# A mixture-of-experts layer: result rows by an indirect transfer that leaves out untaken slots, the table cleared in attention

## The diff under test

The 32 first blocks are no longer written by ScalarE's two plain stores each. GpSimd issues one indirect transfer for each, which writes the 128 half rows of the result tile to row numbers held in a column of `row_at`; a half row of a slot that no token took gets a number past the end of the table and is left out. VectorE works the numbers out once, in turn 0, from the experts' counts. Rows of the first blocks that are not written would hold what was in memory before, so GpSimd clears the whole of their table, 2048 rows, early in attention, by four transfers from a tile of zeros with one bank (512 floats) per partition. Further blocks are stored as before.

```diff
--- before
+++ after
+        zeros = st.sb("zeros", [P, BANK])
+        zeroed, cleared = st.sem("zeroed"), st.sem("cleared")
...
             cut_high(1, Q, 0, EARLY)
+            signal(pool, pool.memset(zeros[:], 0.0), zeroed, 1)
+            rows = clear_rows.rearrange("(q r) (b n) -> q (r b) n", q=P, n=BANK)
+            PART = rows.shape[1] // 4
+            for i in range(4):
+                pool.dma_start(rows[:, i * PART:(i + 1) * PART, :],
+                               zeros[:].unsqueeze(1).to_broadcast([P, PART, BANK])).then_inc(cleared, 16)
             with pool.Fori(0, heads - 2) as h:
                 head(h, 2)
             head(heads - 2, 1)
             head(heads - 1, 0)
+            pool.wait_ge(cleared, 16 * 4)
...
+            do.go(pool.iota(R["expert_row"][:], [[2 * SLOTS, E]], base=-2, channel_multiplier=0, **kw))
...
+        half, place, lead = (st.sb(n, [P, 1]) for n in ("half", "place", "lead"))
+        beyond, row_f = st.sb("beyond", [P, E]), st.sb("row_f", [P, E])
+        row_at = st.sb("row_at", [P, E], I32)
...
+        def stored_before(i, extra):
+
+            return i * 32 - E * 16 if extra else i * 16
...
                 if not first:
-                    act.wait_ge(sem["stored"], i * 32)
-                signal(act, act.activation(y[:, 1, :], ps[:, 5, :], ACT.Copy), sem["y_kept_s"], i + 1)
+                    act.wait_ge(sem["stored"], stored_before(i, extra))
+                ins = act.activation(y[:, 1, :], ps[:, 5, :], ACT.Copy)
+                if not extra:
+                    ins.then_inc(sem["y_kept_s"], 1)
+                    return
+                signal(act, ins, sem["y_kept_s"], i + 1)
                 act.wait_ge(sem["y_kept_v"], i + 1)
                 for c in range(2):
...
             n_items = act.value_load(R["n_items"][0:1, 0:1], min_val=0, max_val=ITEMS)
-            wait_apart(act, sem["stored"], (n_items + E) * 32)
+            wait_apart(act, sem["stored"], n_items * 32 + E * 16)
+
+        @block.gpsimd
+        def _(pool):
+            halves = y_dram.rearrange("s (c n) -> (s c) n", c=2)
+            pool.wait_ge(sem["rows_ready"], 1)
+            for i in range(E):
+                pool.wait_ge(sem["y_kept_v"], i + 1)
+                pool.wait_ge(sem["y_kept_s"], i + 1)
+                pool.indirect_dma_start(out=halves, out_offset=bass.IndirectOffsetOnAxis(ap=row_at[:, i:i + 1], axis=0),
+                                        in_=y[:].rearrange("p b n -> p (b n)"), in_offset=None,
+                                        bounds_check=halves.shape[0] - 1, oob_is_err=False
+                                        ).then_inc(sem["stored"], 16)
...
+            def number_rows():
+                do = Chain(v, sem["row_steps"])
+                do(v.tensor_scalar(half[:], R["own_index"][:], SLOTS + 0.5, None, ALU.is_gt))
+                do(v.scalar_tensor_tensor(place[:], half[:], -float(SLOTS), R["own_index"][:], ALU.mult, ALU.add))
+                do(v.scalar_tensor_tensor(lead[:], place[:], 2.0, half[:], ALU.mult, ALU.add))
+                do(v.tensor_scalar(beyond[:], R["count"][:], place[:, 0:1], None, ALU.is_lt))
+                do(v.scalar_tensor_tensor(row_f[:], beyond[:], float(BEYOND), R["expert_row"][:], ALU.mult, ALU.add))
+                v.tensor_scalar(row_at[:], row_f[:], lead[:, 0:1], None, ALU.add).then_inc(sem["rows_ready"], 1)
...
                     choose(1)
+                    number_rows()
                     number_items()
...
-                    v.wait_ge(sem["stored"], i * 32)
+                    v.wait_ge(sem["stored"], stored_before(i, extra))
...
                         attention(nc, C, norm_parts, head_w, v_rows, sb_q_g, sb_k_g, sb_out_g, mixed_dram, SB // P,
+                                  clear_rows=y_dram[0:E * SLOTS, :], mix=
                                   mix_w)
```

More of the change, by code:

```diff
@@ L478, in ahead, with attention @@
             self.load(sp, 0, n)
-def attention(nc, C, norm_parts, weights, v_rows, q_gain, k_gain, out_gain, mixed_dram, heads, mix):
+def attention(nc, C, norm_parts, weights, v_rows, q_gain, k_gain, out_gain, mixed_dram, heads, mix, clear_rows):
     norm_h, norm_l = norm_parts
@@ L1916, in route @@
         slot_f, over, order, take, slot_at = (R[n] for n in ("slot_f", "over", "order", "take", "slot_no"))
-        count = st.sb("count", [P, E])
+        count = R["count"]
         ones_row = st.sb("ones_row", [P, NB * E])
@@ L2038, in _ @@
             do.wait()
+BEYOND = 1 << 20
 class ExpertWeights:
@@ L2086, in experts @@
         y = st.sb("y", [P, 2, BANK])
+        half, place, lead = (st.sb(n, [P, 1]) for n in ("half", "place", "lead"))
+        beyond, row_f = st.sb("beyond", [P, E]), st.sb("row_f", [P, E])
+        row_at = st.sb("row_at", [P, E], I32)
         ps = st.psum()
         sem = {n: st.sem(n) for n in ("gain_in", "take_steps", "take", "gathered", "x_in", "x_turned", "items_ready",
-                                      "item_steps", "item_ready", "item_turned",
-                                      "x_scaled", "up_used", "up_done",
+                                      "item_steps", "item_ready", "item_turned", "rows_ready",
+                                      "x_scaled", "up_used", "up_done", "row_steps",
                                       "sigmoid", "gated", "hidden", "hid_turned", "hid_kept", "down_used",
@@ L2105, in turns @@
                         expert = eng.value_load(R["item_expert"][0:1, ds(i, 1)], min_val=0, max_val=E - 1)
-                        turn(i + E, expert, (i + E) * SLOTS, False)
+                        turn(i + E, expert, (i + E) * SLOTS, False, True)
                     eng.nop()
@@ L2115, in _, with turn @@
             ahead(sp)
-            def turn(i, expert, row, first):
+            def turn(i, expert, row, first, extra=False):
                 if first:
@@ L2724, in layer @@
              "own_index": hold(keep, "own_index", [P, 1]),
+             "count": hold(keep, "count", [P, E]), "expert_row": hold(keep, "expert_row", [P, E]),
              "n_items": hold(keep, "n_items", [P, 1], I32),
```

## The program it belongs to

```python
def reference(x, p, ...):                       # x: 512 tokens x 2048
    xn = rms_norm(x, ln1_g)
    proj = xn @ w_in
    sb = stick_breaking_attention(q, k, v)      # 8 heads of 128
    rw = rwkv7_time_mix(u, ...)                 # 16 heads of 64
    x = x + concatenate([sb, rw]) @ w_out
    hn = rms_norm(x, ln2_g)
    x = x + hier_moe(hn, ...)                   # 32 experts, 2048 -> 2 x 512 -> 2048
    gate = sigmoid(rms_norm(x) @ ple_gate)
    return x + rms_norm((p @ ple_proj) * gate, ple_norm_g)

def hier_moe(h, ...):                           # top-1 group of 4, then top-2 of its 8 experts
    ...
    y_pad = lax.map(expert_block, ...)          # (silu(x @ gate) * (x @ up)) @ w_down[e]
    y = y_pad[dest] * w_sorted[:, None]
    return segment_sum(y, tok_sorted)           # every token adds the rows of its two experts
```

## Where the time went without the edit

| | before |
|---|---|
| time, median of 3 (range) | 2587.08 us (2586.63 to 2588.45) |
| profiled execution: its time, its span | 2590.87 us, 2589.1 us |
| TensorE busy | 2390.8 us, 92% of the span |
| VectorE, ScalarE, GpSimd busy | 922.8, 737.5, 404.8 us |
| granted TensorE clock, mean | 0.974 |
| HBM read, written | 546.56 MB, 30.93 MB |
| result stores, 64 of 256 KB, median to landing | 6.8 us |
| expert stage | about 1370 to 2350 us of the span |

### Its profile

How to read it: one execution, slowest core, us unless ns; L and a number is a source line. 1 busy time by engine, 2 the same in 40 slices (tenths; PEclk the granted TensorE clock), 3 DMA queues, 4 the chain that set the end, 5 groups by cost and what they waited for, 6 DMA issues and landing times. The chain is left out here.

```text
span 2589.1 us, 39798 instructions
## 1 busy us (share of the span) xinstructions
PE 2390.8 (92%) x15752; PEld 1419.5 (55%) x15753; DVE 922.8 (36%) x1961; ACT 737.5 (28%) x1231; POOL 404.8 (16%) x501
## 2 busy tenths in 40 slices
PE   6989998999999999879959999999999999998997
PEld 5867776766776667657743333333333333334786
DVE  3234443444445443445442111112111111114576
ACT  4137775232232232255420000000000000003664
POOL 2022222634445434200000000000000000001000
PEclk9999999999999999779979999999999999998999
DMA  6322231211111110075559999999999999996555
GB/s 221 129 60 71 67 79 47 67 44 43 44 45 45 44 45 18 3 247 189 170 212 380 422 422 421 421 421 422 421 422 421 421 421 421 422 422 231 183 183 183
DMA packets 212905, 579.25 MB, mean 224 GB/s; under 512 B 31312, under 2 KB 120144, under 8 KB 160080
## 3 DMA queue, kind: packets, MB, share of 16 engines
q1 hardware_dynamic: 205936, 544.49, 55.1%
q0 software_dynamic: 1728, 16.25, 1.8%
q10 hardware_dynamic: 5120, 16.78, 1.6%
HBM read 546.56 MB, written 30.93 MB: 223 GB/s over the span
## 5 line engine op out<-in xcount | busy, mean ns | idle before, releaser
L2163 PE MATMUL moe_ps<-moe_w_up,moe_x_T 128*64 128x512 f32 x2048 | 450.5, 593 | 40.2 <-DMA moe_w_up<-in_w_up 39.4
L2163 PEld LDWEIGHTS moe_ps<-moe_w_up,moe_x_T 128*64 128x64 f32 x2048 | 144.7, 137 | 339.6 <-issue 270.0
L2136 PE MATMUL moe_ps<-x_rows,take 128*64 128x512 f32 x1056 | 241.1, 599 | 14.7 <-PEq L45 14.7
L2184 PE MATMUL moe_ps<-moe_w_down,moe_hid_T 128*64 128x512 f32 x1024 | 232.2, 595 | 0.0
L1061 PE MATMUL mix_ps<-norm_high,mix_w_high 128*128 128x512 f32 x384 | 179.9, 468 | 11.2 <-POOL mix_w_low L1567 9.8
L2268 DVE TENSOR_TENSOR moe_hid<-moe_sig,moe_ps 128x256 f32<-128x256 f32 x32 | 13.5, 421 | 470.8 <-ACT moe_sig L2208 470.8
L2370 POOL DMA_INDIRECT tail_y<-expert_rows,slot x8 | 10.2, 1274 | 1058.0 <-POOLq L45 1024.4
L2136 PEld LDWEIGHTS moe_ps<-x_rows,take 128*64 128x64 f32 x1056 | 73.7, 138 | 153.1 <-issue 153.1
L1061 PE MATMUL mix_ps<-norm_high,mix_w_low 128*128 128x512 f32 x384 | 152.4, 397 | 0.0
L1061 PE MATMUL mix_ps<-norm_low,mix_w_high 128*128 128x512 f32 x384 | 152.2, 396 | 0.0
L2208 ACT ACTIVATE moe_sig<-moe_ps 128x256 f32<-128x256 f32 x32 | 12.3, 384 | 465.3 <-PE moe_ps L2163 465.3
(11 more groups left out here) (390 smaller groups left out, 4269.1 us busy)
## 6 DMA issues: line engine op xcount, KB each, us to landing
moe_w_up<-in_w_up SPq DMA_DIRECT2D x128, 2048.0 KB, 24.7
moe_w_down<-in_w_down SPq DMA_DIRECT2D x64, 2048.0 KB, 21.4
out_weights<-in_w_out SPq DMA_DIRECT2D x64, 512.0 KB, 3.9
tail_weights<-in_ple_gate SPq DMA_DIRECT2D x64, 512.0 KB, 4.3
mix_w_rkv<-in_w_in SPq DMA_DIRECT2D x52, 512.0 KB, 3.8
attn_w_qk<-in_w_in SPq DMA_DIRECT2D x16, 1024.0 KB, 5.5
expert_rows<-moe_y ACTq DMA_DIRECT2D x64, 256.0 KB, 6.8
values_weights<-in_w_in SPq DMA_DIRECT2D x8, 1024.0 KB, 15.8
```

What stands on the lines that cost most here:

```text
L2136: ins = pe.matmul(ps[64 * c:64 * c + 64, 6 + b, :], take[:, t, :], x_rows[:, t, (2 * c + b) * BANK:(2 * c + b + 1) * BANK], start=(t == 0) ...
L2163: ins = pe.matmul(ps[64 * c:64 * c + 64, 2, :].rearrange("p (a f) -> p a f", a=2), x_T[:, k, :], cols[:, :, c, :], start=(k == 0), stop=(k ...
L2184: ins = pe.matmul(ps[64 * c:64 * c + 64, 4 + b, :], hid_T[:, f % 2, f // 2, :], w_d[:, n, s, (2 * c + b) * BANK:(2 * c + b + 1) * BANK], s ...
```

## On the chip

Change in run time: -0.17%.

The changed kernel takes 2584.62 us (median of 20 runs, 2580.76 to 2589.45), the kernel before 2588.5 us (20 runs beside it). The ratio is 0.9983, with a 95% interval of 0.9977 to 0.999. By the ratio that is 4.4 us faster, between 2.6 and 6.0 us; the two medians differ by 3.9. The profiled executions took 2582.98 us against 2590.87 us, and their spans 2581.2 against 2589.1, so this pair differs by 7.9 us, more than the medians do. Single runs of one kernel lie up to 10 us apart.

A forecast was written before the change was run, and what follows sets the result against it. The prediction took the expert stage to be bound by DMA of the weights at 421 GB/s. It summed -14 (rows left out) + 2 (clear's issues) + 1 (stage's end) = -11 us, to 2576 us, range 2563 to 2599.

The forecast's parts named there:

- The expert stage is bound by DMA and the result rows sit on it.: Expert stage: a turn's 13.11 MB at 421 GB/s take 31.1 us, against TensorE's own pace of about 29.5 us.
- Half of the 16.8 MB is left out, worth 20 us, but the engines with the first rows save less, so 14 us.: Expert stage's result stores: 8.4 MB go, but a weight load waits for the slowest engine; 14 us saved instead of 20.
- The clear's transfer is hidden, since the DMA share is 0.25 there; 2 us for GpSimd's issues.: Early attention: clearing 16.78 MB costs no transfer time; issuing 2 KB pieces fits GpSimd's 6.16 us idle, charged 2 us.
- The stage's end pays 1 us more.: End of expert stage: GpSimd issues the last store in a step of its own, about 1 us more.
- The strongest way to a slower kernel: making the clear's many pieces holds GpSimd some 30 us and stalls attention.: Attention: all but 6 us of the hold stalls, and the scatter saves little: 2600 us; slower by over 0.2%: 0.20.

## Afterwards

### Why the prediction missed

The changed kernel is 4.4 us faster than before by the ratio of their runs; forecast were 11 us, to 2576 us.

- *The expert stage is bound by DMA and the result rows sit on it.* Right. The rate stayed at 421 GB/s, late turns (one expert each) went from 31.1 to mostly 30.5 us, and TensorE's wait for the up weights from 39.4 to 26.4 us.
- *Half of the 16.8 MB is left out, worth 20 us, but the engines with the first rows save less, so 14 us.* Right in size, and in mechanism as far as the runs can tell: the stage gained 13.4 us. The turns of the changed kernel fit one engine that holds the slots 0 to 3 and 32 to 35 of each block. It leaves out four of its eight half rows where an expert has at most 32 tokens, fewer at 33 to 35, and none from 36 on; the tokens of the first 31 experts let it leave out 81 of 248, at 0.156 us each an estimate of 12.6 us. With the taken rows packed into few groups of partitions, same bytes, the gain was gone: 18.3 us more than with the change. Spread evenly, the stage was 3.9 us shorter than with the change, though some turns came out 0.14 us shorter than the fullest group of partitions would give, which stays open.
- *The clear's transfer is hidden, since the DMA share is 0.25 there; 2 us for GpSimd's issues.* This is the step that failed. The clear costs 8.0 us in attention: the first head's output is stored at 218.81 us instead of 210.84, and the delay stays. With the clear alone added to the kernel before, the head was 8.2 us late too. What the clear delays is a load of the next head's weights, for which GpSimd waited 14.8 us with the masks of the current head behind it; TensorE then waited 5.4 us for a mask, and its next eight matmuls took 4.63 us at a granted clock of 0.50 instead of 2.32 at 1.00. GpSimd's issues took 4.69 us and cost nothing: with as many pieces and a quarter of the bytes they took 4.68 us, and the head was 0.35 us late. A low mean share of 0.25 says that the engines are mostly free; it does not say that a load which someone waits for can stand more than 40 us of full queues. From 180 to 205 us the clear and the weights got 2242 and 2243 packets, of 4037 against 508 bytes, and a load of 1 MB took up to 29.3 us instead of 5.5.
- *The stage's end pays 1 us more.* Right. From the last sigmoid to the tail's first gather it takes 22.9 us instead of 21.9: the issue of the last result comes 0.6 us later, and the gather 0.4 us later after that.
- *The strongest way to a slower kernel: making the clear's many pieces holds GpSimd some 30 us and stalls attention.* It named the right stage and the wrong holder. The four issues of 2048 pieces took 1.17 us each, where those of the old clear took 0.55 (median). No row stood behind the 30 us.

The main cause of the measured outcome: writing only the taken rows took 13.4 us from the expert stage, and the clear gave 8.0 us back by delaying the attention weights. With 1.0 us more at the stage's end the sum is -4.4 us, as the runs show (4.4, between 2.6 and 6.0). So close an agreement is in part luck, since the profiled pair differs by 7.9 us and 3.5 us of that lie where the change hardly acts. With a forecast of 8 instead of 2 for the clear, the same sum would have given 2582 us.

### What to carry to other kernels

Before a bulk transfer is put where DMA looks idle, ask which small load is waited for there, how large its packets are against the bulk's, and how much slack it has; here 512-byte packets against 4 KB ones stretched a load fivefold. A wait of TensorE can cost more than its length: here the matmuls behind a wait of 5.4 us ran at half the clock. What a transfer saves by leaving rows out depends on how the taken rows lie over the partitions, so spread them; the same rows packed into few groups of partitions saved nothing. Ask also whether a clear is needed at all. In this kernel only the tail's gathers read the table, at the rows of each token's two slots, and these are all taken; no run leaves the clear out, so what that would give back isn't measured. Check it turn by turn in the trace, where 0.3 us show, when medians scatter by several.

### What the runs showed of the hardware

- A row that the scatter leaves out still shows as a small packet: GpSimd's queue has 10496 packets, of which 1728 were there before and 4160 come with the clear (5888 with the clear alone); the other 4608 are 2048 written half rows, 512 completions (16 for each of 32 transfers, as the counts suggest) and 2048 more. The packets under 512 bytes rose from 31312 to 32913, as they do if these 2048 are small: 2048, 512, and 64 for the clear, less 1024 of the queue of ScalarE's stores, which is gone. Turns of 30.52 us at 421 GB/s leave no room for a large price of them.
- The clear's 8192 pieces of 2 KB went as 4096 packets of 4 KB, and with a quarter of the bytes its 8192 pieces of 512 bytes as 1024 packets (2816 less 1728, less 64 completions): pieces are joined to 4 KB packets. The delay went with the packets and bytes, and not with the number of pieces.
- An indirect transfer of 128 rows held GpSimd for 0.96 us, a plain one of 2048 pieces for 1.17 us.
